# Norm slices, modulated chunks, filler matmuls and panel loads rearranged in a two-FFN layer on eight cores

**Profile.** One profiled execution on the slowest core, in us unless ns is written; L12 is line 12 of the kernel. 1 busy time (PEld: TensorE's weight loads), 2 busy tenths in 40 slices (PEclk: granted clock), 3 DMA queues, 4 the chain that ended last, 5 costly groups with the idle time before them and its releaser, 6 DMA issues.

```text
span 1303.2 us, 19003 instructions; the slowest of 8 cores (1294.9 to 1303.2 us)
## 1 busy us (share of the span) xinstructions
PE 1241.9 (95%) x6648; PEld 571.7 (44%) x6648; DVE 522.1 (40%) x808; ACT 396.9 (30%) x646; POOL 176.2 (14%) x298
## 2 busy tenths in 40 slices
PE   3799999999999999989999989999999999999996
PEld 0344444444444444344444444444444444444444
DVE  3233134211333344466467766512243212432456
ACT  5244100111000245567645345611100111001343
POOL 3112000100001011110435222300001000000000
PEclk8799999999999999989999999999999999999999
DMA  9993635547725210010412233804303111020113
GB/s 206 171 224 58 105 65 92 88 69 113 116 43 83 65 65 33 1 34 1 98 26 50 90 97 52 143 1 69 61 2 65 33 33 33 1 49 1 65 65 130
DMA packets 35084, 91.05 MB, mean 70 GB/s; under 512 B 4016, under 2 KB 10672, under 8 KB 32816
## 3 DMA queue, kind: packets, MB, share of 16 engines
q0 software_dynamic: 22464, 66.30, 29.8%
q1 hardware_dynamic: 12528, 23.54, 5.1%
HBM read 137.24 MB, written 14.68 MB: 117 GB/s over the span
## 4 chain that ended last, share of the span: by engine, by line
PE 85%; DMA 7%; DVE 3%; ACT 2%; issue 2%; POOL 1%; DVEq 0%; ACTq 0%; POOLq 0%
PE ps L236 84%; DMA sb_arena<-w_ada 7%; ACT sb_arena L249 2%; DVE sb_arena L264 2%; DVE sb_arena L253 1%; POOL sb_arena L233 1%; ACT L249 0%; PE ps L240 0%; POOL sb_arena L253 0%; DVEq L141 0%; DVE sb_arena L260 0%; POOL sb_arena L260 0%; ACTq L141 0%; DVE sb_modT L253 0%; POOL sb_arena L258 0%
## 5 line engine op out<-in xcount | busy, mean ns | idle before, releaser
L236 PE MATMUL ps<-sb_arena 128*128 128x512 bf16 (+5 forms) x5840 | 1187.6, 366 | 24.5 <-ACT sb_arena L249 10.2
L236 PEld LDWEIGHTS ps<-sb_arena 128*128 128x128 bf16 (+3 forms) x5840 | 534.6, 98 | 664.4 <-issue 72.2
L249 ACT ACTIVATE sb_arena<-ps 128x512 f32<-128x512 f32 (+3 forms) x281 | 166.1, 599 | 691.7 <-PE ps L236 689.4
L253 DVE TENSOR_TENSOR sb_arena<-sb_arena,ps 128x512 bf16<-128x512 f32 (+1 forms) x208 | 142.9, 687 | 461.3 <-PE ps L236 413.9
L264 DVE SCALAR_TENSOR_TENSOR sb_arena<-ps,sb_der,sb_arena 128x512 f32<-128x512 f32 (+1 forms) x200 | 145.1, 728 | 154.0 <-PE ps L236 154.0
L249 ACT ACTIVATE sb_arena<-sb_arena 128x512 bf16<-128x512 f32 (+4 forms) x193 | 123.3, 659 | 73.5 <-DVE sb_arena L264 63.1
L233 POOL DMA_DIRECT2D sb_arena<-w_ffn x88 | 47.1, 545 | 432.3 <-PE ps L236 388.3
L253 DVE TENSOR_TENSOR sb_arena<-sb_arena 128x512 f32<-128x512 f32 (+1 forms) x98 | 65.7, 713 | 46.7 <-ACT sb_arena L249 46.7
L260 POOL TENSOR_SCALAR sb_arena<-sb_arena,sb_der,sb_modT 128x512 bf16<-128x512 f32 x40 | 35.8, 896 | 246.8 <-DVE sb_arena L253 225.9
L264 DVE SCALAR_TENSOR_TENSOR sb_arena<-sb_arena,sb_vec 128x512 f32<-128x512 f32 (+1 forms) x72 | 53.3, 758 | 24.5 <-ACT sb_arena L249 18.0
L249 ACT ACTIVATE sb_arena<-sb_arena,sb_modT,sb_der 128x512 bf16<-128x512 f32 x48 | 38.6, 812 | 66.7 <-DVE sb_arena L253 41.8
(11 more groups left out here) (41 smaller groups left out, 155.4 us busy)
## 6 DMA issues: line engine op xcount, KB each, us to landing
sb_arena<-w_ffn POOLq DMA_DIRECT2D x44, 512.0 KB, 8.5
sb_arena<-w_ada POOLq DMA_DIRECT2D x36, 512.0 KB, 8.7
sb_arena<-w_ffn POOLq DMA_DIRECT2D x44, 256.0 KB, 9.6
y<-sb_arena SPq DMA_DIRECT2D x24, 256.0 KB, 2.4
sb_arena<-x POOLq DMA_DIRECT2D x4, 1024.0 KB, 11.7
sb_arena<-x SPq DMA_DIRECT2D x4, 1024.0 KB, 16.1
xspill<-sb_arena SPq DMA_DIRECT2D x4, 1024.0 KB, 3.9
sb_arena<-xspill SPq DMA_DIRECT2D x4, 1024.0 KB, 7.0
```

The costliest lines, as they stand in the source:

```text
L236: return P.add("pe", lambda e: e.matmul(out, lhsT, rhs, start=start, stop=stop), reads=flat(reads), writes=flat(writes))
L249: return P.add("act", lambda e: e.activation(out=out, in_=in_, func=func, **kw), reads=flat(reads), writes=flat(writes))
L253: return P.add(eng, lambda e: e.tensor_tensor(out=out, in0=in0, in1=in1, op=op), reads=flat(reads), writes=flat(writes))
```

**Starting point.**

| what | before |
|---|---|
| time, median of 3 (lowest to highest) | 1303.02 us (1302.78 to 1303.41) |
| profiled execution | 1304.77 us |
| its span, slowest core | 1303.2 us |
| TensorE busy, share, matmuls | 1241.9 us, 95%, 6648 |
| VectorE, ScalarE, Pool busy | 522.1, 396.9, 176.2 us |
| mean granted TensorE clock of that core | 0.982 of full |
| TensorE's waits: for ScalarE, for w_ada, for VectorE (two lines) | 26.3, 8.4, 7.9 and 4.2 us |

**Reference program.**

```python
def block(x, mods, ...):
    m = lambda i: mods[:, i, None, :]
    h = rmsnorm(x, norm_ffn1) * (1.0 + m(1)) + m(0)
    x = x + 0.5 * m(2) * swiglu(h, w1_ffn1, w3_ffn1, w2_ffn1)
    h = rmsnorm(x, norm_mix) * (1.0 + m(4)) + m(3)
    mix, s_f, s_b = mixer(h, ...)        # chunked GLA and short convolution
    x = x + m(5) * mix
    h = rmsnorm(x, norm_ffn2) * (1.0 + m(7)) + m(6)
    x = x + 0.5 * m(8) * swiglu(h, w1_ffn2, w3_ffn2, w2_ffn2)
    return x, s_f, s_b
# swiglu(h, w1, w3, w2) = (silu(h @ w1) * (h @ w3)) @ w2
# mods = silu(c) @ w_ada + b_ada, nine vectors of 1024; d_model 1024, d_ff 2816
# y = rmsnorm(x, final_norm)
```

**Patch.**

- The inverse root (Ln, Exp) becomes a slice of its own, behind the sum, where squares are made in the downs.
- In the last group of the first FFN each up and down has its own number of ticks (`PLAN`); "w" emits a Silu of one column. The second FFN keeps its old numbers (`FREE`).
- In the mixer's norm, blocks 2 and 3 scale and shift all chunks on Pool.
- Before the second, third and fourth of the first bursts, four matmuls of ones with the constant `rmask` go into a bank that nobody reads then; `rmask` is filled earlier.
- The first panel pair of place 3 is loaded ahead of the first eight w2 tiles.
- Block 2's first-norm slices and two panel jobs get other places in the loops.

```diff
--- before.py
+++ after.py
@@ -342,11 +342,12 @@
             def stats(k0, n):
                 for kc in range(k0, k0 + n):
                     mm(ps[:, 7, :], onesB[:], bf(SQ + kc * KB, 512), kc == 0, kc == 7, [t_ones, st["sq"][kc]], [t_ps[7]])
-                if k0 + n == 8:
-                    r = f32(RSTD + sl * 2 * KB, 512)
-                    st["r"] = P.alloc("rstd%d" % sl, RSTD + sl * 2 * KB, 2 * KB)
-                    act(r, ps[:, 7, :], AF.Ln, [t_ps[7]], [st["r"]], scale=1.0 / D, bias=EPS)
-                    act(r, r, AF.Exp, [st["r"]], [st["r"]], scale=-0.5)
+
+            def root():
+                r = f32(RSTD + sl * 2 * KB, 512)
+                st["r"] = P.alloc("rstd%d" % sl, RSTD + sl * 2 * KB, 2 * KB)
+                act(r, ps[:, 7, :], AF.Ln, [t_ps[7]], [st["r"]], scale=1.0 / D, bias=EPS)
+                act(r, r, AF.Exp, [st["r"]], [st["r"]], scale=-0.5)
 
             def app(kc):
                 apply(kc, f32(RSTD + sl * 2 * KB, 512), st["r"])
@@ -354,13 +355,13 @@
             out = []
             if done is None:
                 out += [(lambda k0=k0: squares(k0, 2)) for k0 in (0, 2, 4, 6)]
-                out += [lambda: stats(0, 4), lambda: stats(4, 4)]
+                out += [lambda: stats(0, 4), lambda: (stats(4, 4), root())]
             else:
-                out += [lambda: stats(0, 8)]
+                out += [lambda: stats(0, 8), root]
             out += [(lambda kc=kc: app(kc)) for kc in range(8)]
             return out
 
-        def mod_apply(blk, gm_col, t_gm, sh_mod):
+        def mod_apply(blk, gm_col, t_gm, sh_mod, pool_only=False):
             def f(kc, r, t_r):
                 i = nrm["t"] % 4
                 nrm["t"] += 1
@@ -370,7 +371,7 @@
                 gm = der[:, gm_col + kc:gm_col + kc + 1]
                 sh = modT[:, sh_mod * 8 + kc:sh_mod * 8 + kc + 1]
                 rd = [t_t, t_gm, t_mod[sh_mod * 4 + kc // 2]]
-                if kc % 2 == 1:
+                if pool_only or kc % 2 == 1:
                     ts("pool", hv(kc, blk), tv, gm, sh, ALU.mult, ALU.add, rd, [t_h[kc][blk]])
                 else:
                     act(hv(kc, blk), tv, AF.Identity, rd, [t_h[kc][blk]], scale=gm, bias=sh)
@@ -488,6 +489,8 @@
             if i == 1:
                 F1.load_pair(0, 0)
         memset("dve", onesB[:], 1.0, [t_ones])
+        memset("dve", rmask[:], 1.0, [t_rm])
+        memset("dve", rmask[:, 0:512:128], 0.0, [t_rm])
         F1.load_pair(1, 1)
         F1.load_pair(2, 2)
         load_x(2, [F1.pair[2][1][1]], "sp")
@@ -525,6 +528,9 @@
                         act(hv(kc, blk), pre[(kc, blk)][0], AF.Identity, rd, [t_h[kc][blk]], scale=gm, bias=sh)
                     else:
                         ts("dve", hv(kc, blk), pre[(kc, blk)][0], gm, sh, ALU.mult, ALU.add, rd, [t_h[kc][blk]])
+
+            for i in range(4 if j else 0):
+                mm(ps[:, 7, :], onesB[:], rmask[:], i == 0, i == 3, [t_ones, t_rm], [t_ps[7]])
             for f, blk, ba, bb in first:
                 for (w, t_w), b in zip(F1.pair[0], (ba, bb)):
                     for kc in (2 * j, 2 * j + 1):
@@ -542,8 +548,6 @@
         ts("dve", der[:, NBD:NBD + 4], vcol(BD, 4), -1.0, None, ALU.mult, None, [t_vec], [t_cst2])
         ts("dve", der[:, W0F:W0F + 4], vcol(CW, 4), vcol(FL + 1), None, ALU.mult, None, [t_vec], [t_cst2])
         ts("dve", der[:, W2F:W2F + 4], vcol(CW + 8, 4), vcol(FL + 1), None, ALU.mult, None, [t_vec], [t_cst2])
-        memset("dve", rmask[:], 1.0, [t_rm])
-        memset("dve", rmask[:, 0:512:128], 0.0, [t_rm])
 
         class Place:
 
@@ -581,8 +585,8 @@
         pl3 = Place(3, [("a", 2, 0), ("a", 2, 2), ("w", 3), ("a", 3, 0), ("a", 3, 2), ("a", 4, 0), ("a", 4, 2), ("w", 7),
                         ("a", 8, 0), ("a", 8, 2)])
         pl0 = Place(0, [("a", m, h) for m in (5, 6, 7) for h in (0, 2)] + [("w", 8)])
+        pl3.load()
         F1.load_w2(0, 8)
-        pl3.load()
 
         def ffn_first(F, order, norm_of, hooks, ticks0=(3,) * 6):
             for i, blk in enumerate(order):
@@ -600,11 +604,9 @@
 
         later(2, norm1(2))
         F1.up(1, 1, 1)
-        for f in range(2, 6):
-            for blk in range(2):
-                F1.up(f, blk, f)
-                if f >= 4 or (f == 3 and blk == 1):
-                    tick(3)
+        for i in range(8):
+            F1.up(2 + i // 2, i % 2, 2 + i // 2)
+            tick((0, 0, 0, 4, 3, 3, 3, 1)[i])
         later(3, norm1(3))
         for blk in (2, 3):
             need(blk)
@@ -635,7 +637,7 @@
         pl3.step()
         for i in range(32):
             F1.down(8, 8, i // 4, i % 4)
-            if i in (8, 18):
+            if i in (11, 22):
                 pl3.step()
         F1.load_w2(16, 6)
 
@@ -650,24 +652,35 @@
 
         LAST = [("u", 0, 0, 6), ("u", 1, 0, 6), ("d", 0), ("u", 2, 0, 6), ("d", 1), ("u", 3, 0, 2), ("d", 2), ("u", 3, 2, 6), ("d", 3)]
 
-        def ffn_last(F, order, after_down, steps, nb=2):
-
-            for e in steps:
+        PLAN = [[0] * 6, [0] * 6, [0] * 8, [2] * 6, [0] * 8, [1, 0], [1, "w", 0, 0, 0, 0, 0, 0], [2, 2, 2, 3],
+                [1, 0, 0, 0, 1, 1, 1, 1]]
+        FREE = [[2] * (e[3] - e[2]) if e[0] == "u" else [1] * 8 for e in LAST]
+
+        def ffn_last(F, order, after_down, steps, plan, nb=2):
+
+
+            def behind(n):
+                if n == "w":
+                    act(warm[:], vcol(CC, 1), AF.Silu, [t_vec], [t_warm])
+                else:
+                    tick(n)
+
+            for e, ticks in zip(steps, plan):
                 blk = order[e[1]]
                 if e[0] == "u":
-                    for f in range(16 + e[2], 16 + e[3]):
+                    for f, n in zip(range(16 + e[2], 16 + e[3]), ticks):
                         F.up(f, blk, f - 16)
-                        tick(2)
+                        behind(n)
                 else:
                     sq = {}
                     for d in range(8):
                         F.down(16, 6, d, blk, nb)
                         square(sq, blk, d)
-                        tick(1)
+                        behind(ticks[d])
                     after_down(e[1], blk, sq)
 
         def norm3(blk, sq):
-            return norm_slices(blk, mod_apply(blk, GMM, t_dr["GMM"], 3), sq)
+            return norm_slices(blk, mod_apply(blk, GMM, t_dr["GMM"], 3, blk >= 2), sq)
 
         def after1(i, blk, sq):
             if i < 2:
@@ -681,7 +694,7 @@
 
         for i in range(4):
             wqkA.append(load_at("wqk%d" % i, O_WQK + i * 2 * KB, 2 * KB, wqk_d[i], 1024))
-        ffn_last(F1, range(NB), after1, LAST, 3)
+        ffn_last(F1, range(NB), after1, LAST, PLAN, 3)
 
 
         O_KT = [0, 8 * KB]
@@ -1232,7 +1245,7 @@
                     tick(1)
             return [stats] + [(lambda d=d: app(d)) for d in range(8)]
 
-        ffn_last(F2, ORD, after2, LAST[:-1], 3)
+        ffn_last(F2, ORD, after2, LAST[:-1], FREE, 3)
         for d in range(8):
             src = t_x[d][ORD[3]]
             for hf in range(2):
```

**Effect.** Faster: a run takes 0.93% less time than it did.

The changed kernel took 1291.01 us (median) against 1303.22 us of the kernel before in the same comparison: a ratio of 0.9907, 95% interval 0.9884 to 0.9929. In a second comparison, on another chip, it was 1292.32 against 1307.6 us, 0.9882 (0.9867 to 0.9897). It is faster by about 1%. In the first comparison one execution in four of either kernel was in a slow state, above 1500 us; the ratios leave such executions out, while the medians count them.

A forecast was written before the change was run, and what follows sets the result against it. TensorE, busy 95% of the span, was taken to bound the kernel; 3 + 4.5 + 8.5 = 16 us took 1303 to 1287, taken as 1288 us, range 1282 to 1296.

The forecast's parts named there:

- the join: Between first FFN and mixer: reordering removes TensorE waits of 1.84, 2.78 and 3.58 us and slow matmuls; counted 8.5 us.
- the start: First bursts: filler matmuls keep the full clock; could free about 5 us, counted 3 because block 2's x arrives no earlier.
- panels: Panel loads ahead of w2 and two moved panel jobs remove waits of 1.88 and 1.44 us; with slow matmuls, 4.5 us.
- VectorE's share: Between first FFN and mixer: the part of the waits due to VectorE, expected to stay, so only 8.5 us was counted.
- order on ScalarE: Claimed cause of the waits: Ln, Exp, table loads and VectorE-bound chunks ahead of Silu and v copies; removal counted 8.5 us.
- the panels ahead of w2: Loading panels before w2 removes the 1.88 us TensorE wait at 96.6, with slow matmuls behind it.
- The fillers: Four ones-matmuls fill each 1.65 us gap and should carry full clock through bursts three and four into the steady work.
- That limit: At the start: block 2's x arrives no earlier and its squares queue ahead of ScalarE's evictions; 3 us counted, not 5.
- strongest way to the slower side: Serial Pool becomes latest for blocks 2 and 3, ScalarE stalls on x, every wait returns elsewhere: 1307 us; slower 0.03.
- The two panel jobs: Moving two panel jobs removes the 1.44 us TensorE wait at 361.6.
- The final norm's split slice: In the final norm: splitting the slice should cost nothing.

**Why the prediction was right, and which terms were off.**

The main cause of the gain is the join of the first FFN and the mixer. On every core it takes 128.3 us after the change, where it took 138.6 to 141.2 before, and with this part alone put back the kernel took 1302.5 us, 10.2 more than the changed kernel (1292.3); the two ran on different chips, with nearly equal times of the kernel before (1307.3 and 1307.6).

**The forecast of 1288 us (1282 to 1296) held: 1291.0.** It summed 3 us for the start, 4.5 for panels and 8.5 for the join. The direction and the main term were right; the first two terms were too large and the third too small. That the sum came within 3 us is in part luck, since these errors have opposite signs.

**The join, counted 8.5 us.** It gave 10.3 us in the median core, since all but 0.31 of the waits of 1.84, 2.78 and 3.58 us went, and with them the slow matmuls behind. The prediction kept 3 us back for VectorE's share, and that was not needed. Its reason, order on ScalarE, is borne out, but it took both parts of the change to be needed, and they are largely substitutes. With the new ticks alone the kernel took 1293.4 us and the join 129.0, with the Pool chunks alone 1294.4 and 130.7, against 1292.3 and 128.3 with both and 1302.5 and 140.1 (on most cores) with neither. A wait in the downs behind Ln and Exp, 1.84 us, goes only with the ticks. The wait of 2.78 us came from a delay that was handed on: Ln and Exp with their table loads delayed Silu once, and the chunks on ScalarE, each waiting 2.16 us for VectorE ahead of the next Silu, kept it late at a period of 3.45 us, as long as an up. Taking away either the delay or the chunks that handed it on was enough. The wait of 3.58 us at the transposes came from ScalarE's copies out of PSUM, which stood behind two chunks that waited 1.20 and 2.36 us for VectorE; with Pool chunks none stands there, and with the new ticks one that waits 0.89 us. The Trainium skill, page "PSUM — Partial Sum Buffer", section "Engine vs sequencer instructions", calls the queues of ScalarE, VectorE and GpSimd strict FIFO; the trace agrees: before, Silu started at 524.69, as the chunk begun at 523.97 and 0.81 us long came to its end.

One figure would size the table loads too high. The page "ScalarE: Activation LUTs" of the Trainium skill, section "What ACT_TABLE_LOAD costs", gives about 2.66 us for a switch, a load of 1283 ns and a drain of about 1380 ns. The load measures 1.28 us here, but with the Pool chunks alone Exp ended at 515.68, the load began at 515.70 and the Silu after it started at 516.99: no such drain shows, and the measurement decides.

**The start, counted 3 us, and the panels ahead of w2, counted about 3.** Together they moved block 3's sum of squares by 1.2 us in the median core (104.9 to 103.7). The fillers did what was forecast of them: the granted clock from 50 to 55 us rose from 0.74 to 1.00 in one core, from a mix of both levels to the upper one (2.4 GHz). Block 2's sum of squares on TensorE started 2.5 us earlier in the median core (80.3 to 77.8), but part of that was lost at once: from its start to the next matmul it took 2.6 us in place of 1.7, since it waits for squares of block 2's x. That limit the prediction had named. Taking the fillers out again moved block 3's sum by 0.5 to 1.2 us and the time by 1.5 us against another chip, which is not clear of the spread.

The panel, too, came early, and its waits of 0.84 and 1.88 us went; its job ran 2.7 us earlier in the median core (93.6 to 90.9). But from there to block 3's sum it took 13.1 us in place of 11.4. Behind the panel's waits stood one that the prediction did not look for: block 2's first up needs all eight chunks of h, and the eighth application is queued behind the last eviction of the stage. In core 4 VectorE did that eviction at 94.45 and the application at 95.06, Pool finished the chunk at 96.7, and TensorE had waited 3.1 us for Pool by then. Before, VectorE began its last two applications at 95.98, while TensorE waited for the panel until 96.64. With that one slice emitted a unit earlier the waits for Pool fell to 1.2 us, the stretch from the panel job to block 3's sum to 9.7 or 9.8 us on every core, and the kernel took 1287.0 us against 1292.3 beside it. The step that failed is to take a removed wait for a gain without asking which input is the next to come late.

The prediction's strongest way to the slower side, that every wait returns elsewhere (1307 us), came true in this one place and at the late x, not in the join. The start and the panels are not fully placed: with only the join put back the kernel was 4.8 us faster than the kernel before (1302.5 against 1307.3), more than these marks give, and the kernel before has no trace on that chip.

**The two panel jobs, counted 1.4 us.** No core has the wait any more: the stretch from the job near 341 us (after) to the mixer's first sum takes 112.9 us on all of them. Before, four cores took 113.8 to 116.9, with waits of 0.8 to 2.1 us, and four 112.9 or 113.0, without any. So one core's trace could not size this term: it is worth nothing on half the cores and up to 4 us on others (3.3 on the slowest of that execution), and counts since the slowest core sets the time.

**The final norm's split slice, counted nothing.** The second to last sum of squares, of half a block, comes 20.0 us after the sum before it, 19.6 before the change, on every core. That these 0.4 us are the slice's is not shown: with the slice whole again it was 19.6 us in one kernel (the whole join put back) and 20.0 in another (Pool chunks kept). It stays open, and it is small.

**What to carry to other kernels.**

Before a removed wait is booked as a gain, look for the input of the same instruction that comes next to last; a tail that ran under the old wait becomes the new one. When engines hand a delay on at the same period as the work, the waits along that chain are one cause and not several: break the chain at its cheapest link. Two remedies can each take the same waits away, so do not add up what they give alone. Read a wait on all cores before sizing it.

**What was not expected of the hardware.**

The same wait does not always bring the clock down. In the mixer, at about 645 us, every core of the changed kernel has the same TensorE wait of 1.71 us. Core 1 and core 0 (timeline, then the stretches behind it with busy us, instructions, clock, DMA share, GB/s), core 1 first:

```profile
646.02 10.77 PE L236 MATMUL ps<-sb_arena 128*128 128x512 bf16 x76 [1.71 <-DVE sb_arena L253]
...
645.00:650.00 5.00, 3.98 (x28) 1.00 0.00 0
650.00:655.00 5.00, 5.00 (x43) 1.00 0.01 3
```

```profile
648.79 12.40 PE L236 MATMUL ps<-sb_arena 128*128 128x512 bf16 x75 [1.71 <-DVE sb_arena L253]
...
645.00:650.00 5.00, 3.29 (x23) 0.90 0.00 0
650.00:655.00 5.00, 5.00 (x35) 0.76 0.00 0
```

In core 0 part of the matmuls behind it ran at the lower level of 1.2 GHz and the stretch took 12.40 us in place of 10.77. In the profiled executions this met three cores of the kernel before, two of the changed kernel, six of it on the second chip, and one of the kernel with the earlier slice; it is 1.6 us on whichever core has it. Of the other kernels it met one core with the join put back, none with the new ticks alone, five with the Pool chunks alone and seven without the fillers. Such a difference between two versions is not theirs until the same stretch has been compared on all cores.
